# A first projection in four phases over quarters of k instead of two phases over halves, with the modulation of its input produced by quarters, and a reordering around the residual transitions

## What was changed

In layer 0 the first ten pairs are run in four phases of ten units, each over four k-chunks (`win_phase`, the loop over `ph`). Batches 0 and 1 are ordered so that each of their halves holds a quarter of the shift and of the scale; each half is copied, turned and added to the bias on its own (`by_quarter`, `turns_to`), and the first unit follows 16 loads of `w_ada` instead of 32. Every phase after the first adds its result into `z` on VectorE. In layer 0 these pairs use three products of 256 columns (`three`) where six of them used one of 256 and one of 512. Between units, layer 0's projection takes 1.22 queue entries a unit instead of one; batch 2 is laid over 26 instead of 36 units, the two batches after it over fewer units, and a unit counts toward them by its k-chunks. The rest reorders single steps: the rotary key later, `hold` one pair later in layer 0, and around the second normalization the weight splits after the unit's own steps or at the new `split` marks. Cut to its core:

```diff
--- before.py
+++ after.py
...
 
-BATCHES = [(0, (0, 1, 2, 3, 8, 9, 10, 11)), (0, (4, 5, 6, 7, 12, 13, 14, 15))]
+
+BATCHES = [(0, (0, 1, 8, 9, 2, 3, 10, 11)), (0, (4, 5, 12, 13, 6, 7, 14, 15))]
 BATCHES += [(l, tuple(range(8 * v, 8 * v + 8))) for l in range(L) for v in range(6) if (l, v) >= (0, 2)]
...
 
-    return 1 if l == 0 and pair in EARLY_PAIRS else 0
+    return 3 if l == 0 and pair in EARLY_PAIRS else 0
+
+
+def two_products(l, pair):
+    return l > 0 and pair in TWO_PAIRS
+
+
+def by_quarter(batch):
+    return batch < 2
+
+
+def turns_to(batch, d=1):
+
+    return 2 * batch + d + 1 if by_quarter(batch) else batch + 3
 
...
                 self.add("ald", m)
-        if g % 8 == 7:
-            self.add("acopy", g // 8)
-            self.turns.append([1, g // 8])
+        if g % 8 == 7 or (by_quarter(g // 8) and g % 4 == 3):
+            self.add("acopy", g // 8, g % 8 // 4)
+            self.turns.append([1, g // 8, g % 8 // 4])
         self.ada_g += 1
...
         while self.turns and self.turns[0][0] <= 0:
-            _, b = self.turns.pop(0)
-            self.add("aturn", b)
-            self.add("madd", b)
+            _, b, d = self.turns.pop(0)
+            self.add("aturn", b, d)
+            self.add("madd", b, d)
         while self.sums and self.sums[0][0] <= 0:
...
             if d == 1:
-                self.add("acopy", b)
-                self.turns.append([TURN_LAG, b])
+                self.add("acopy", b, d)
+                self.turns.append([TURN_LAG, b, d])
 
...
 
-    def ada(self):
+    def ada(self, share):
         had = len(self.turns)
         self.tick()
-        self.ada_debt += self.ada_rate * (self.weight if self.vector_next() else 1)
+        self.ada_debt += self.ada_rate * share * (self.weight if self.vector_next() else 1)
         if self.hold or self.ada_g >= min(self.ada_end, 8 * N_BATCH):
...
                 self.vector_part()
-        elif self.ada_debt >= 1 and not self.sums and not (self.ada_g % 8 == 0 and (had or self.turns)):
+        elif self.ada_debt >= 1 and not self.sums and not (self.ada_g % (4 if by_quarter(self.ada_g // 8) else 8) == 0 and (had or self.turns)):
             self.ada_debt -= 1
...
     def ada_flush(self):
-        self.ada_flush_for(self.ada_end // 8)
+        self.ada_flush_for(self.ada_end / 8)
 
...
             self.pop()
-            self.ada()
+            self.ada(Unit(*f).kt / (16 if f[0] == "kr" else 4))
         u = len(self.units)
...
         self.add("places")
-        while self.ada_g < 8:
+        while self.ada_g < 4:
             self.burst()
         self.turn_now()
-        self.add("onep", 0, 0, 0, 8)
-        for n in range(4):
+        self.add("onep", 0, 0, 0, 4)
+        for n in range(2):
             self.items(0, "n1", (2 * n, 2 * n + 1))
-            self.add("first", min(n + 1, SPLITS))
-
-
-
-        a, b = EARLY_PAIRS[:2]
-        order = [(a, 0), (b, 0), (a, 4), (b, 4)] + [(pair, k0) for pair in EARLY_PAIRS[2:] for k0 in (0, 4)]
-        for n, (pair, k0) in enumerate(order):
-            if n == 2:
-                self.ada_over(2, len(order) - 4)
-            if n == len(order) - 2:
-                self.ada_flush()
-                groups = self.item_groups(0, "n1", range(8, 16), 2)
-                self.queue.extend([[("onep", 0, 0, 8, 16)] + groups[0]] + groups[1:])
-            self.unit("win", 0, pair, 0, k0, 4, k0 == 0, k0 == 4, 0)
-            if k0 == 4:
+            self.add("first", (2, SPLITS)[n])
+
+
+        for ph in range(3):
+            for n, pair in enumerate(EARLY_PAIRS):
+                if n == 0:
+                    self.ada_over(1 + ph / 2, len(EARLY_PAIRS) - 2)
+                    self.ada_debt = 0
+                if n == len(EARLY_PAIRS) - 2:
+                    self.ada_flush()
+                    groups = self.item_groups(0, "n1", range(4 * ph + 4, 4 * ph + 8), 2)
+                    self.queue.extend([[("onep", 0, 0, 4 * ph + 4, 4 * ph + 8)] + groups[0]] + groups[1:])
+                self.unit("win", 0, pair, 0, 4 * ph, 4, True, True, ph)
                 for c in range(2):
-                    self.add("copy", 0, pair, c, 0)
+                    self.add("addz" if ph else "copy", 0, pair, c, ph)
 
...
     def projection(self, l):
+
+        self.pace = 1.22 if l == 0 else 1.0
         for h in range(2):
             self.add("bias", l, h)
-        self.ada_over(3 if l == 0 else 10, 36)
+        self.ada_over(*((3, 26) if l == 0 else (10, 36)))
         if l > 0:
...
                     self.add("copy", l, pair, c, 0)
-        ks = (8, 12) if l == 0 else (0, 4, 8, 12)
-        a, b = EARLY_PAIRS[:2]
-        order = [(a, 8), (b, 8), (a, 12), (b, 12)] if l == 0 else []
-        order += [(pair, k0) for pair in EARLY_PAIRS[2:] for k0 in ks]
+        ks = (12,) if l == 0 else (0, 4, 8, 12)
+        order = [(pair, k0) for pair in EARLY_PAIRS[0 if l == 0 else 2:] for k0 in ks]
         for pair, k0 in order:
...
 
-                self.ada_over(5 if l == 0 else 11, 4 * len(LATE_PAIRS[LATE_PAIRS.index(pair):]) - 2 + 24 + 8)
+                self.ada_over(5 if l == 0 else 11, 4 * len(LATE_PAIRS[LATE_PAIRS.index(pair):]) - 3 + (9, 24)[l])
             if pair == "kr":
...
         self.drain()
+        self.pace = 1.0
         self.ada_flush_for(6 * l + 3)
...
         q.extend([[("krgain", l)], [("ukvjob", l, 0)] + qa[0],
-                  [("krot", l), ("krturn", l), ("ukvjob", l, 1), ("sq", l, J_MK, 0)] + qa[1],
+                  [("ukvjob", l, 1), ("sq", l, J_MK, 0)] + qa[1],
                   [("ukvjob", l, 2), ("ms", l, J_MK, 0), ("sq", l, J_MK, 1)],
-                  [("uqjob", l, 0), ("ms", l, J_MK, 1), ("sq", l, J_MK, 2)],
+                  [("uqjob", l, 0), ("krot", l), ("krturn", l), ("ms", l, J_MK, 1), ("sq", l, J_MK, 2)],
                   [("uqjob", l, 1), ("ms", l, J_MK, 2), ("root", l, J_MK), ("inv", l, J_MK), ("sq", l, J_MQ, 0),
...
         for n, (pair, x) in enumerate(order):
-            self.hold = pair >= 6
+            self.hold = pair >= (7, 6)[l]
             if n == 4:
...
         self.add("ms", l, j, 0)
+        if j == J_N2:
+            self.add("split")
 
...
         self.items(l, what, range(0, 4))
+        if j == J_N2:
+            self.add("split")
         for k0 in range(0, 16, 4):
...
             own = own[n:]
+            x = self.units[t[1]] if t[0] == "mm" else None
+            if x and (x.what, x.ph, x.i, x.last) == ("wout", 1, 7, False):
+
+                steps.extend(own)
+                continue
+            if ("split",) in own:
+                for x in own:
+                    if x == ("split",):
+                        splits(split + 1)
+                    else:
+                        steps.append(x)
+                splits()
+                continue
             ready = [x for x in own if x[0] == "av" or (x[0] == "prob" and ("exp", *x[1:]) not in own)]
...
 
-            sp.wait_ge(ada_used, 4 * 8 - 2)
+            sp.wait_ge(ada_used, 4 * 4 - 2)
             for u, x_ in enumerate(units):
...
                             pool.wait_ge(part_mixed, num["vpart", m - ADAS] + 1)
-                    if 32 <= m < 32 + ADAS:
-
-                        pool.wait_ge(w_loaded[(m - 31) // 2], 16)
+                    if 16 <= m < 16 + ADAS:
+
+                        pool.wait_ge(w_loaded[(m - 15) // 2], 16)
                     kt, width, c0, k0 = 4, 256, groups[part // 4 % 8] * 256, part % 4 * 4
...
                     l, pair, c_, ph = t[1:]
-                    wait_emptied(dve, ("win", l, pair, c_, 0))
+                    wait_emptied(dve, ("win", l, pair, c_, ph - 1))
                     b = wait_full(dve, ("win", *t[1:]))
                     a = ch(z, 2 * pair + c_)
-                    if pair in TWO_PAIRS:
-                        order.after(tt(a, b[:, S:2 * S], a, ALU.add))
                     tt(a, b[:, 0:S], a, ALU.add).then_inc(emptied_dve, 1)
-                elif kind == "copy" and t[2] in TWO_PAIRS:
+                elif kind == "copy" and two_products(*t[1:3]):
                     l, pair, c_, ph = t[1:]
```

More of the change, by code:

```diff
@@ L634, in empties @@
         if k in ("copy", "addz"):
-            return ("act" if k == "copy" and t[2] not in TWO_PAIRS else "dve"), [("win", *t[1:])]
+            return ("act" if k == "copy" and not two_products(*t[1:3]) else "dve"), [("win", *t[1:])]
         if k == "res":
@@ L900, in batch_of @@
         def batch_of(l, vec):
-            return 6 * l + vec + 1
+            return turns_to(6 * l + vec)
         def wait_emptied(eng, key):
@@ L1137, in _ @@
                                 i_ = mm(b[:, 0:S], hx[:, ca + S:ca + S + P], whi[:, a:a + S], False, stop)
-                            elif x_.what == "win" and x_.i not in TWO_PAIRS:
+                            elif x_.what == "win" and not two_products(x_.l, x_.i):
                                 i_ = three(b[:, 0:S], wh, wl, hi(hx, k), lo(hx, k), start, stop)
@@ L1191, in _ @@
                         pe.wait_ge(cond_ready, 1)
```

(35 more changed lines are left out.)

## The computation

```python
cond = jax.nn.silu(c)
for l in range(DEPTH):                                   # DEPTH = 2
    mod = (cond @ w_ada[l] + b_ada[l])[:, None, :]       # w_ada[l]: 2048 x 12288
    sh1, sc1, g1, sh2, sc2, g2 = jnp.split(mod, 6, axis=-1)
    h = rms_norm(x) * (1.0 + sc1) + sh1
    z = h @ w_in[l]                                      # the first projection, 4160 columns
    ...                                                  # three head groups: out_a, out_b, out_c
    mix = jnp.concatenate([out_a, out_b, out_c], axis=-1) @ w_out[l]
    x = x + g1 * mix
    h = rms_norm(x) * (1.0 + sc2) + sh2
    x = x + g2 * conv_ffn(h, ffn_w_up[l], ffn_conv_w[l], ffn_conv_b[l], ffn_w_down[l])
```

## Baseline

| | |
|---|---|
| time, median of 3 runs (lowest, highest) | 2477.64 us (2476.08, 2481.76) |
| the profiled execution, its time | 2481.75 us |
| the profiled execution, its span | 2479.6 us |
| mean granted TensorE clock | 0.972 |
| TensorE matmul busy | 2381.6 us, 96% |
| VectorE busy | 1851.6 us, 75% |
| ScalarE busy | 1145.9 us, 46% |
| HBM read | 592.30 MB, 240 GB/s over the span |

### One profiled run, no edit

One profiled execution on the slowest core, in us unless ns is written; L12 is line 12 of the kernel. 1 busy time (PEld: TensorE's weight loads), 2 busy tenths in 40 slices (PEclk: granted clock), 3 DMA queues, 4 the chain that ended last, 5 costly groups with the idle time before them and its releaser, 6 DMA issues.

```text
span 2479.6 us, 38202 instructions
## 1 busy us (share of the span) xinstructions
PE 2381.6 (96%) x15360; PEld 2057.1 (83%) x15360; DVE 1851.6 (75%) x2555; ACT 1145.9 (46%) x1613; POOL 301.2 (12%) x433
## 2 busy tenths in 40 slices
PE   6889999989999999999999999898999999999999
PEld 2568988868888888888887899888888888888888
DVE  2447876769998889888987676566999667766775
ACT  2233664345453455445444365535545345544553
POOL 3231321130101000110031121002010000000000
PEclk8799998989999999999999999989999999999999
DMA  8988886777989888988887877456797566656664
GB/s 297 340 276 274 264 277 199 239 266 231 296 283 325 276 260 264 296 293 259 256 272 245 260 222 224 128 165 205 236 295 239 189 189 192 188 191 191 188 191 148
DMA packets 450512, 596.90 MB, mean 241 GB/s; under 512 B 24172, under 2 KB 397984, under 8 KB 450080
## 3 DMA queue, kind: packets, MB, share of 16 engines
q1 hardware_dynamic: 394640, 392.47, 49.3%
q0 software_dynamic: 55296, 201.35, 25.1%
q10 hardware_dynamic: 400, 0.65, 0.1%
HBM read 592.30 MB, written 2.10 MB: 240 GB/s over the span
## 4 chain that ended last, share of the span: by engine, by line
PE 78%; DVE 11%; issue 4%; DMA 3%; ACT 3%; POOL 0%; ACTq 0%; DVEq 0%
PE bank L1073 78%; DVE wlo L1646 3%; DMA ada<-in_w_ada_dram 3%; DVE acc L1640 2%; ACT whi L1399 1%; DVE T L1665 1%; DMA rows<-in_b_ada_dram 0%; DVE r L1714 0%; DVE T L1729 0%; DVE yg L1672 0%; ACT hx L1467 0%; ACT sc_s L1520 0%; DMA raw<-in_ffn_w_up_dram 0%; DVE yv L1672 0%; DVE hx L1750 0%
## 5 line engine op out<-in xcount | busy, mean ns | idle before, releaser
L1073 PE MATMUL bank<-hx,whi 128*128 128x512 f32 (+1 forms) x4480 | 1366.1, 365 | 4.2 <-DVE hx L1874 3.0
L1646 DVE TENSOR_TENSOR wlo<-raw,whi 128x1024 fp32r<-128x1024 f32 (+2 forms) x774 | 910.8, 1182 | 470.7 <-ACT whi L1399 469.4
L1399 ACT ACTIVATE whi<-raw 128x1024 fp32r<-128x1024 f32 (+2 forms) x774 | 780.5, 1018 | 836.9 <-PE bank L1073 803.7
L1073 PE MATMUL bank<-hx,wlo 128*128 128x256 f32 x3840 | 1090.7, 284 | 25.9 <-DVE hx L1750 17.9
L1073 PEld LDWEIGHTS bank<-hx,whi 128*128 128x128 f32 x4480 | 806.3, 190 | 147.2 <-issue 7.7
L1073 PEld LDWEIGHTS bank<-hx,wlo 128*128 128x128 f32 x3840 | 734.1, 191 | 44.4 <-issue 18.9
L1073 PE MATMUL bank<-mx,whi 128*128 128x512 f32 (+1 forms) x2096 | 618.1, 359 | 0.0
L1073 PE MATMUL bank<-mx,wlo 128*128 128x256 f32 x1728 | 489.5, 283 | 0.0
L1073 PEld LDWEIGHTS bank<-mx,whi 128*128 128x128 f32 x2096 | 375.2, 192 | 65.7 <-issue 9.0
L1042 POOL DMA_DIRECT2D ada<-in_w_ada_dram x384 | 237.2, 620 | 1503.3 <-DVE acc L1640 914.5
L1073 PEld LDWEIGHTS bank<-mx,wlo 128*128 128x128 f32 x1728 | 331.2, 192 | 1.9 <-issue 1.2
(11 more groups left out here) (163 smaller groups left out, 1279.6 us busy)
## 6 DMA issues: line engine op xcount, KB each, us to landing
ada<-in_w_ada_dram POOLq DMA_DIRECT2D x384, 512.0 KB, 5.7
raw<-in_ffn_w_up_dram SPq DMA_DIRECT2D x352, 512.0 KB, 4.6
raw<-in_ffn_w_down_dram SPq DMA_DIRECT2D x176, 512.0 KB, 4.5
raw<-in_w_in_dram SPq DMA_DIRECT2D x128, 512.0 KB, 5.1
raw<-in_w_out_dram SPq DMA_DIRECT2D x48, 512.0 KB, 4.4
raw<-in_w_out_dram SPq DMA_DIRECT2D x32, 256.0 KB, 4.0
raw<-in_mla_w_uq_dram SPq DMA_DIRECT2D x12, 384.0 KB, 3.2
raw<-in_mla_w_ukv_dram SPq DMA_DIRECT2D x6, 512.0 KB, 5.2
```

The source lines that it names most:

```text
L1073: return pe.matmul(out_, lhsT, rhs, start=start, stop=stop, skip_group_check=True)
L1399: return act.activation(out_, in_, ACT.Copy)
L1646: i_ = tt(dst, src, high.bitcast(F32), ALU.subtract)
```

## Timing with the edit

About level: a run takes 0.23% less time than it did.

The kernel after takes 2473.80 us (median of 20 runs, 2470.61 to 2478.56), the kernel before 2480.43 us (20 runs, 2471.13 to 2487.63). The ratio is 0.9977, interval 0.9969 to 0.9985: faster by 6.6 us in medians, less than a third of the forecast of 21 us. The profiled span goes from 2479.6 to 2473.7 us.

What follows compares the result with a forecast made beforehand. The prediction took transfers, not TensorE, to bound the opening. Early pairs ending 27 us sooner, less 6 us, with reordered splits and `hold` at zero to a few us, gave about 21 us faster: 2456.5 us, range 2443 to 2470 us.

Steps and rivals of the forecast that it cites:

- the four phases 27 us less 6 us: Layer 0's early pairs: ending 27 us sooner, less 6 us for lost cover and VectorE's additions, about 21 us faster.
- the reordered splits and `hold`: Single steps reordered beside the four phases: counted at zero to a few us.
- The first unit starts 24 us sooner, at 55 us: Opening: 16 of 32 `ada` loads leave the front of the first unit, 24 us at 346 GB/s; start near 55 us.
- Three phases of 39 us each: Early pairs: each phase carries 13.6 MB, 39 us at 346 GB/s; three end near 173 us.
- Before, the early pairs end near 232 us, and ten units take some 29 us: After the last hand-over: ten units need about half of twenty units' 57.45 us; early pairs end near 205, not 232 us.
- The step of 27 us: End of the early pairs: near 205 us instead of 232 us, as ten units are left instead of twenty.
- Of the gain 6 us are lost to fewer units of cover: Heads, statistics and batch 2: ten units fewer cover them, and VectorE gets more additions; 6 us taken off.
- The extra work crowds VectorE: Units from 200 to 480 us: crowded VectorE and ScalarE make splits late, giving 2483 us; slower by over 0.2%: chance 0.05.

## Afterwards

### Why the prediction was wrong

**The measured gain comes from a step that the prediction priced at nothing, and the change that was to bring the gain cost time.** All the reorderings of single steps, with two phases as before, took 14.2 us off (2466.69 us against 2480.88 us of the kernel before in the same series); the four phases on top of them gave 7.1 us back (2473.80 us). The prediction had it the other way: the four phases 27 us less 6 us, the reordered splits and `hold` "zero to a few us", and nothing said of the rotary key.

**The reorderings.** With the rotary key's turn moved alone the kernel took 2469.53 us against 2480.88 us, 11.4 us less. The wait was there in the trace of before: 4.3 us in layer 0 and 4.7 us in layer 1, in the table of who waited for whom, and behind each of them TensorE ran on at a granted clock of 0.66 and 0.52 over the next 5 us. This term of the sum was judged by its length in the diff and not by the waits at the steps that it moves.

**The four phases, forecast to bring 21 us.** Without the reorderings they, with their pace and their spread of the modulation loads, took 2493.77 us, 12.9 us above before; on top of the reorderings they cost 7.1 us. The two costs differ, so the parts of this change do not simply add up. The step that failed is that early pairs which end sooner carry their lead through to the end of the kernel. The lead came out at 12.4 us instead of 27 us; 2.9 us of it were left at the out projection, and none at the up projection. That the time fell as forecast was luck: the reason given for it did not hold.

Point by point:

- *The first unit starts 24 us sooner, at 55 us.* Right: 54.83 us instead of 78.93 us, 24.1 us sooner.
- *Three phases of 39 us each.* Too short: 48.9, 43.6 and 44.9 us. The forecast divided bytes by 346 GB/s; that rate holds inside a phase (349 GB/s between 120 and 140 us) and not at the hand-over (251 GB/s between 100 and 120 us, where GpSimd issued no load of modulation for 14.4 us). The last hand-over came at 194.85 us instead of 173 us. The Trainium skill says under "Issuing engines are not separate DMA queues" (DMA: Bandwidth & Descriptors) that transfers issued by several engines run on the same 16 DMA engines and interleave; the trace agrees, with GpSimd's and SyncE's loads together at 349 GB/s in the kernel before and after alike, in 120 to 140 us.
- *Before, the early pairs end near 232 us, and ten units take some 29 us.* Misread: the 57.45 us after the last hand-over were one piece of the chain of waits, not the twenty units. These took 74 us, to the last addition at 248.43 us. After, the last ten units took 41.2 us, to 236.05 us and not 205 us. The step of 27 us was 12.4 us.
- *Of the gain 6 us are lost to fewer units of cover*, that is, of matrix work behind which short steps can hide. More was: at the out projection's first matmul 9.5 of the 12.4 us are gone (357.47 against 360.40 us). The queries and keys of the first head group are complete at 217.9 us before and at 219.1 us after, and four early units follow instead of eight. TensorE's waits between 200 and 349 us rise from 1.9 to 8.3 us, which alone is about what was taken off, and its granted clock falls from 1.00 to 0.98. With one queue entry a unit instead of 1.22 the time stays (2473.29 us): the waits move.
- *The extra work crowds VectorE.* Not so: it is busy 33.93 of 40 us between 280 and 320 us, where it had been 34.93 us, and 1855.2 instead of 1851.6 us over the whole span. What grew are waits for single short steps.
- *Not forecast at all: the modulation of the second normalization comes later.* Its first load leaves 26 us later (173.8 instead of 147.8 us), as the program places it behind three quarters of the early pairs' units instead of half. The first up matmul starts 0.8 us later than before (552.75 against 551.95 us). With the loads and additions of these batches made light, four phases and two took the same time (2460.52 and 2461.64 us) instead of 7.1 us apart. The early pairs' lead was lost ahead of the out projection even so.

The sum, in medians: reorderings -14.2 us, four phases on top of them +7.1 us, together -7.1 us, beside a measured -6.6 us.

### What to carry to other kernels

A stage that ends sooner is worth only what the work tied to it can start sooner: ask which results the next chain needs, and when they are complete. Before a reordering is priced at zero, read the wait at each step that it moves; a short step behind a long one in an engine's order can hold up TensorE for microseconds, here 4.3 and 4.7 us. And where transfers bind, what is loaded sooner pushes something else back, here the modulation that the next stage needed.

### What was not expected of the hardware

A wait of TensorE cost more than its length. Behind the waits of 4.3 and 4.7 us for the rotary key, ahead of which the granted clock was 1.00, it was 0.66 and 0.52 over the next 5 us; with the waits gone it stayed at 1.00, and the kernel gained 11.4 us where the two waits sum to 9.0 us.

TensorE's matmul busy share hides all of this: it is 96% before (2480 us), after (2474 us), with the reorderings alone (2467 us) and with the four phases alone (2494 us). The Trainium skill calls it a poor measure of the distance to the peak (Trainium Kernel Development and Optimization, Best Practices); these four runs show that it does not tell these kernels apart either. The rows of who waited for whom and the granted clock do.
